# Eight-core decoder trunk: smaller tiles and another order of loads at the head, sample tables ahead of the x reloads, one denominator matmul

**Profiler page.** One profiled execution on the slowest core, in us unless ns is written; L12 is line 12 of the kernel. 1 busy time (PEld: TensorE's weight loads), 2 busy tenths in 40 slices (PEclk: granted clock), 3 DMA queues, 4 the chain that ended last, 5 costly groups with the idle time before them and its releaser, 6 DMA issues.

```text
span 3003.6 us, 58093 instructions; the slowest of 8 cores (2995.0 to 3003.6 us)
## 1 busy us (share of the span) xinstructions
PE 2889.6 (96%) x18922; PEld 1638.3 (55%) x18922; DVE 1322.2 (44%) x2773; ACT 1167.5 (39%) x2278; POOL 1233.7 (41%) x1322
## 2 busy tenths in 40 slices
PE   5999999989999999999999999998999999999999
PEld 2455556545676555555555555554565555555555
DVE  2532542442544532552453255345425624734643
ACT  4422532533535522532452253235235325424522
POOL 0733354254342733453263325424333532632632
PEclk9999999999999999999999999999899999999999
DMA  9454454555588674455346444459546556465563
GB/s 197 85 93 78 85 102 86 96 109 103 106 150 176 135 136 78 81 113 93 64 87 118 76 85 76 93 125 186 96 83 117 103 97 108 81 120 92 92 110 76
DMA packets 79602, 314.39 MB, mean 105 GB/s; under 512 B 18000, under 2 KB 38480, under 8 KB 50000
## 3 DMA queue, kind: packets, MB, share of 16 engines
q0 software_dynamic: 45024, 263.34, 50.2%
q1 hardware_dynamic: 34288, 47.34, 5.6%
HBM read 562.68 MB, written 19.15 MB: 194 GB/s over the span
## 4 chain that ended last, share of the span: by engine, by line
PE 87%; ACT 3%; issue 3%; SPq 2%; DVE 2%; DMA 1%; POOL 1%; ACTq 0%; DVEq 0%; POOLq 0%
PE ps L863 52%; PE ps L1033 13%; PE ps L1046 8%; PE ps L1001 4%; PE ps L965 4%; PE ps L924 1%; PE ps L900 1%; PE ps L955 1%; PE ps L874 1%; SPq L1522 1%; PE ps L948 1%; ACT ps L1100 1%; DMA yp<-tmp 1%; POOL bt L1449 1%; PE ps L1012 0%
## 5 line engine op out<-in xcount | busy, mean ns | idle before, releaser
L863 PE MATMUL ps<-xnT,ring 128*128 128x384 bf16 (+5 forms) x10320 | 1888.6, 330 | 44.5 <-DMA ring<-wp 13.9
L863 PEld LDWEIGHTS ps<-xnT,ring 128*128 128x128 bf16 x10320 | 967.4, 98 | 781.1 <-issue 110.5
L1369 DVE SCALAR_TENSOR_TENSOR tmp<-tmp,ps 128x384 f32<-128x384 f32 (+3 forms) x576 | 325.2, 566 | 834.9 <-ACT tmp L1178 591.1
L1178 ACT ACTIVATE tmp<-ps,BGH 128x384 f32<-128x384 f32 (+3 forms) x576 | 339.7, 590 | 820.4 <-PE ps L863 804.9
L1507 POOL TENSOR_TENSOR tmp<-tmp 128x384 f32<-128x384 f32 (+3 forms) x192 | 194.8, 1015 | 519.7 <-DVE tmp L1369 519.6
L1449 POOL TENSOR_TENSOR bt<-PAB,BIAS 128x512 bf16<-128x512 f32 x288 | 359.2, 1272 | 101.8 <-ACT PAB L1121 83.9
L1395 POOL DMA_DIRECT2D ring<-wp x240 | 136.1, 567 | 626.5 <-PE ps L889 240.3
L1033 PE MATMUL ps<-PAB,ring 128*128 128x384 bf16 (+3 forms) x1536 | 319.1, 330 | 1.7 <-DVE tmp L1196 1.4
L1046 PE MATMUL ps<-MBR,ring 128*128 128x384 bf16 (+3 forms) x1536 | 280.5, 332 | 2.2 <-DVE tmp L1383 2.1
L1507 POOL TENSOR_TENSOR MBR<-tmp 128x384 bf16<-128x384 f32 (+3 forms) x192 | 195.9, 1020 | 198.2 <-DVE tmp L1369 186.1
L1060 ACT ACTIVATE tmp<-ps 128x384 f32<-128x384 f32 (+3 forms) x208 | 100.7, 484 | 329.7 <-PE ps L863 327.1
(11 more groups left out here) (113 smaller groups left out, 2318.3 us busy)
## 6 DMA issues: line engine op xcount, KB each, us to landing
ring<-wp POOLq DMA_DIRECT2D x132, 1024.0 KB, 8.8
ring<-wp POOLq DMA_DIRECT2D x96, 1152.0 KB, 9.7
ring<-wp POOLq DMA_DIRECT2D x12, 512.0 KB, 5.0
xT<-xp SPq DMA_DIRECT2D x24, 192.0 KB, 11.5
xT<-xp SPq DMA_DIRECT2D x16, 256.0 KB, 22.7
sko<-ck SPq DMA_DIRECT2D x4, 960.0 KB, 9.8
svo<-cv SPq DMA_DIRECT2D x4, 960.0 KB, 13.9
VNW<-vnw SPq DMA_DIRECT2D x12, 256.0 KB, 7.3
```

Source lines behind the costliest of these rows:

```text
L863: mm = pe.matmul(out, w[:, k, c0:c0 + nc_], xnT[:, k, cols], start=(k == 0), stop=(k == NCH - 1))
L1178: act.activation(TMPS[tg.index][:, 0:tl.n], PSB[psg.index][:, 0:tl.n], AF.Tanh, bias=BGH[:, bcol:bcol + 1], scale=0.5).then_inc(up("tgh", ...
L1369: dve.scalar_tensor_tensor(tg[:, 0:n], tg[:, 0:n], 1.0, PSB[it["psa"].index][:, 0:n], op0=ALU.add, op1=ALU.mult).then_inc(up("tg", key), 1)
```

**Timings so far.**

- time, median of 3 runs: 3008.92 us (3004.67 to 3161.56)
- profiled execution, its own time: 3005.15 us
- span of its slowest core: 3003.6 us
- TensorE matmul busy: 2889.6 us, 96%
- VectorE, ScalarE, GpSimd busy: 1322.2, 1167.5, 1233.7 us
- granted TensorE clock, mean of the core: 0.989
- first matmul of keys in the halo, the tile of 3 and the tile of 4 blocks: at 24.14, 32.58 and 47.24 us
- TensorE without a stretch of waiting from: 52 us

**Computes.**

```python
xn = rmsnorm(x, norm_w)                        # 1024 channels
h = xn @ w_in                                  # 7936 columns, split in 12
q, k, v, z_a, gate_b, gate_c, h_b, z_b, u, v_c, z_c, g = split(h)
y_a = sink_attend(rmsnorm(q), rmsnorm(k), v)   # window 128, 8 q heads, 2 kv heads; sinks in the denominator
y_b = gate_b * causal_conv3(gate_c * h_b)      # 512 channels
y_c = u * (W_s[g] @ rmsnorm(v_c) + b_s[g])     # chunks of 128 positions, 4 groups
m = sum(sigmoid(g_i + b_i) * (silu(z_i) * y_i) @ w_out_i for i in a, b, c)
y = x + m @ w_o
# prompt: 2 x 8192 positions; sample: 128 x 8 positions, with 128 cached keys and values
# outputs: y of both, the last keys, values and conv rows of each layer, and v_c of the sample
```

**Modification.**

- Layer one of the first supertile is cut in tiles of 2, 2 and 3 blocks (before 3 and 4); layers two and three in tiles parted at block 5 (before at block 4, where layer three's first tile was down to one block). Layer four keeps its tiles.
- x comes in pairs of chunks: one DMA moves two of the eight 128-channel chunks.
- The keys' and values' weights are the first DMA on GpSimd's queue and wait for nothing; the four small constant tables follow them. The queries' weights wait for the first tile of x, the two pieces of branch B for the second and the third.
- In layer one of the first supertile, the last tile's keys and values come after the other tiles' queries. The table of position mixing and the second supertile's x are loaded from the ninth dense step on.
- The sample's bias tables are issued at the start of the layer, and the reloads of x (`owed`) from the ninth dense step on.
- The sample's softmax denominators over the cached keys are one matmul of 256 columns for each half of the heads, over a rearranged view, where there were 16 of 16 columns.

```diff
@@ -38,7 +38,7 @@
...
 STS = [
-    [[1, 2, 3], [4, 5, 6, 7]],
+    [[1, 2], [3, 4], [5, 6, 7]],
     [[8, 9, 10, 11], [12, 13, 14]],
@@ -121,7 +121,8 @@
...
-HALO_TILE = Tile(2, -HALO, [0])
+HALO_TILE = Tile(3, -HALO, [0])
+NPAIR = NCH // 2
@@ -204,22 +205,20 @@
...
-        lo = first_out - (L - l)
-        out = []
-        for least in (lo, lo + 1):
-            lst = []
-            for tl in tiles_of(si):
-                keep = [i for i, gb in enumerate(tl.blocks) if gb == "S" or gb >= least]
-                if keep:
-                    lst.append(Tile(tl.t, tl.c0 + 128 * keep[0], tl.blocks[keep[0]:]))
-            out.append(lst)
-        if (si, l) == (0, 0):
-            out[0].insert(0, HALO_TILE)
-        if (si, l) == (0, L - 1):
-            wide = out[1][-1]
-            halves = [Tile(1, wide.c0, wide.blocks[:2]), Tile(2, wide.c0 + 256, wide.blocks[2:], 1)]
-            out = [lst[:-1] + halves for lst in out]
-        return out
+        if si > 0:
+            return [tiles_of(si)] * 2
+        full = tiles_of(0)
+        if l == 0:
+            return [[HALO_TILE] + full, full]
+
+        def part(t, least, until, was):
+            return Tile(t, 128 * (least - 1), list(range(least, until)), was)
+        if l == L - 1:
+            halves = [part(1, 4, 6, 1), part(2, 6, 8, 1)]
+            return [[part(0, 3, 4, 0)] + halves, halves]
+        cut = 5
+        right = part(1, cut, 8, 2 if l == 1 else 1)
+        return [[part(0, l, cut, 1 if l == 1 else 0), right], [part(0, l + 1, cut, 1 if l == 1 else 0), right]]
...
@@ -273,13 +270,14 @@
...
             tag = ("xn", tl.t)
-            lag = 2 if tl.t == 0 else 3
+            lag = (1, 3, 9)[tl.t]
+            wide = 1 if tl.t == 2 else 0
             for c in range(NCH):
-                weave.after(lag + c // 2 * tl.t, squares[c], tag)
-                weave.after(lag + c // 2 * tl.t + tl.t, sums[c], tag)
-            weave.after(lag + 5 * tl.t, factor, tag)
+                weave.after(lag + c // 2 * wide, squares[c], tag)
+                weave.after(lag + c // 2 * wide + wide, sums[c], tag)
+            weave.after(lag + 5 * wide, factor, tag)
             for c in range(NCH):
-                weave.after(lag + (5 + c // 4) * tl.t, products[c], tag)
+                weave.after(lag + 5 * wide, products[c], tag)
@@ -298,6 +296,8 @@
...
                 do("cache", it)
+                if l == 0:
+                    do("bias", Item(si=si, sample=True))
@@ -351,24 +351,23 @@
...
             if (si, l) == (0, 0):
-                for tl in tiles_kv:
+                for tl in tiles_kv[:-1]:
                     kv_long(tl)
-                for tl in tiles:
+                for tl in tiles[:-1]:
                     q_long(tl)
-                weave.after(2, lambda: do("spatial", Item(small=False)))
+                kv_long(tiles[-1])
+                q_long(tiles[-1])
+                weave.after(2, lambda: do("consts", Item()))
             else:
...
                             q_long(full_tl)
-            while owed:
-                do("load", owed.pop(0))
             if l == 0 and sample:
-                do("bias", Item(si=si, sample=True))
                 do("spatial_load", Item(si=si))
             if l == 1 and si + 1 < len(STS) and si > 0:
-                for c in range(NCH):
+                for c in range(NPAIR):
                     do("load_home", Item(si=si + 1, tl=tiles_of(si + 1)[0], c=c, home="X", after=("xn", (si, 0, 0, NCH - 1))))
@@ -450,6 +449,13 @@
...
             for i, fn in enumerate(dense):
+                if i == 8:
+                    while owed:
+                        do("load", owed.pop(0))
+                    if (si, l) == (0, 0):
+                        do("wide_load", Item())
+                        for c in range(NPAIR):
+                            do("load_home", Item(si=1, tl=tiles_of(1)[0], c=c, home="X", after=None))
                 while begun < len(atts) and begun * (len(dense) - 4) <= (i - 2) * len(atts):
@@ -506,8 +512,8 @@
...
             piece_done(W["za"], it["ps"])
-            if sample and l == 0:
-                do("spatial", Item(small=True))
+            if (si, l) == (0, 0) or sample and l == 0:
+                do("spatial", Item(small=sample))
             do("keep_kv", Item(si=si, l=l, lp=prompt_cols // 128, tl=tiles_kv[-1]))
...
@@ -644,8 +650,8 @@
...
                 for tn in tiles_of(si + 1):
-                    for ec in range(8):
-                        owed.append(Item(si=si + 1, tl=tn, c=ec, after=("res", (si, l, tiles[-1].t, ec))))
+                    for pair in range(NPAIR):
+                        owed.append(Item(si=si + 1, tl=tn, c=pair, after=("res", (si, l, tiles[-1].t, 2 * pair + 1))))
     weave.all()
...
@@ -940,13 +946,14 @@
...
                             tp = dict(tile_position=(0, 64)) if par == 1 else {}
-                            for which in range(2):
-                                oap = pso[64 * par:64 * par + 64, 256 * which:256 * which + 256].rearrange("p (c q) -> p c q", c=2)
-                                pe.matmul(oap, Ve[:, slot + 1, kv, 0:64] if which == 0 else ONESB[:, 0:64], new[:, par::2, :],
-                                          start=True, stop=False, skip_group_check=True, **tp)
-                                for nn in range(NSEQ):
-                                    mm = pe.matmul(oap[:, :, nn * TS:(nn + 1) * TS], CV[:, nn, pr] if which == 0 else ONESB[:, 0:64],
-                                                   old[:, nn, par::2, :], start=False, stop=(nn == NSEQ - 1), skip_group_check=True, **tp)
+                            oap, den = [pso[64 * par:64 * par + 64, 256 * i:256 * i + 256].rearrange("p (c q) -> p c q", c=2) for i in range(2)]
+                            pe.matmul(oap, Ve[:, slot + 1, kv, 0:64], new[:, par::2, :], start=True, stop=False, skip_group_check=True, **tp)
+                            for nn in range(NSEQ):
+                                pe.matmul(oap[:, :, nn * TS:(nn + 1) * TS], CV[:, nn, pr], old[:, nn, par::2, :],
+                                          start=False, stop=(nn == NSEQ - 1), skip_group_check=True, **tp)
+                            pe.matmul(den, ONESB[:, 0:64], new[:, par::2, :], start=True, stop=False, skip_group_check=True, **tp)
+                            mm = pe.matmul(den.rearrange("p c (n t) -> p c n t", n=NSEQ), ONESB[:, 0:64], old.rearrange("p n g t -> p g n t")[:, par::2, :, :],
+                                           start=False, stop=True, skip_group_check=True, **tp)
                     else:
...
@@ -1396,17 +1404,17 @@
...
             consts = [(BD64, bd64_d), (IDENTB, ident_d), (TRI, tri_d), (BDM, bdm_d)]
-            for i, (dst, src) in enumerate(consts):
-                pool.dma_start(out=dst[:], in_=src).then_inc(up("constp", "all" if i == len(consts) - 1 else i, 16), 16)
             for what, it in steps[:NSLOTS]:
-                if it["k"] == 0:
+                if it["k"] == 1:
                     q.wait_ge(*at("x_in0_3", 0))
-                elif it["k"] == 1:
+                elif it["k"] == 2:
                     q.wait_ge(*at("x_in1_3", 0))
                 elif it["k"] == 3:
-                    q.wait_ge(*ring_at(1))
+                    q.wait_ge(*at("x_in2_3", 0))
                 fetch(it)
-            pool.dma_start(out=WMT[:], in_=wspt_d.rearrange("l p (g t) -> p l g t", g=4)).then_inc(up("wspl", 0, 16), 16)
+                if it["k"] == 0:
+                    for i, (dst, src) in enumerate(consts):
+                        pool.dma_start(out=dst[:], in_=src).then_inc(up("constp", "all" if i == len(consts) - 1 else i, 16), 16)
             for what, it in steps[NSLOTS:]:
@@ -1419,6 +1427,9 @@
...
                         pool.tensor_copy(Ve[:, 0, :, 0:64], Vb[:, l, :].rearrange("p (k f) -> p k f", k=2)).then_inc(up("prev_v", (si, l)), 1)
+
+                elif what == "wide_load":
+                    pool.dma_start(out=WMT[:], in_=wspt_d.rearrange("l p (g t) -> p l g t", g=4)).then_inc(up("wspl", 0, 16), 16)
...
@@ -1511,27 +1522,27 @@
             q = Once(sp, sems)
             def load(it):
-                tl, c = it["tl"], it["c"]
+                tl, cc = it["tl"], slice(2 * it["c"], 2 * it["c"] + 2)
                 if tl is HALO_TILE:
-                    sp.dma_start(out=HOME["M"][:, c, :], in_=xp[:, c, 0:128]).then_inc(up("xh_in2_%d" % c, 0, 16), 16)
+                    sp.dma_start(out=HOME["M"][:, cc, :], in_=xp[:, cc, 0:128]).then_inc(up("xh_in3_%d" % it["c"], 0, 16), 16)
...
-            for it in first[:2 * NCH]:
+            for it in first[:2 * NPAIR]:
-            for it in first[2 * NCH:]:
+            for it in first[2 * NPAIR:]:
...
```

More of the change, by code:

```diff
@@ L259, in order_of_work @@
     for tl in [HALO_TILE] + tiles_of(0):
-        for c in range(NCH):
+        for c in range(NPAIR):
             do("load", Item(si=0, tl=tl, c=c, after=None))
-    for c in range(NCH):
```

(32 more changed lines are left out.)

**Predicted.** The prediction took TensorE, busy 96% of the span, to set the end, through its own time and few long idle stretches. Terms: +12 - 4 - 15 - 10 - 19 = -36 us, giving 2973 us, range 2960 to 2992.

**After the run.** Run time went down by 1.3%.

The changed kernel takes 2967.3 and 2968.7 us (2968.0 from here on), beside 3008.9 for the kernel before: a ratio of 0.987 (95% interval 0.9848 to 0.9893), 41 us less. The profiled execution has a span of 2965.6 us on its slowest core.

A forecast was written before the change was run, and what follows sets the result against it.

The forecast's parts named there:

- The sample's table: Sample's first attention: its table load, put ahead of 24 x reloads, ends a 15.4 us wait; clock gives some 4 more: -19 us.
- The denominators: In the sample, 256 matmuls of 16 columns, busy 11.9 us, become 16 wider ones of about 2: -10 us.
- The price of small tiles: Layer one's projections: 256 + 256 + 384 columns for 384 + 512 cost 0.020 us more for each of 576 weights: +12 us.
- The head: First 60 us: weights first and small tiles start steady work some 6 us sooner, with 9 us already done: -15 us.
- Layers two and three: Projections there: the new tile widths give back 2 us in layer two and about 2 in layer three, -4 in the sum.
- The strongest way to the other side: Head's bytes decide alone, small tiles cost beyond busy time, x reloads delay weights 15 us at each turn: about 3025 us.

**Why the sum was right and three of its terms were not.**

**The measured outcome.** The change takes 41 us off (3008.9 to 2968.0). Its largest single cause is that the sample's bias tables are issued ahead of the reloads of x: with tables and reloads alone put back, TensorE stood 14.9 us for the table at the sample's first attention, that stage took 115.4 us instead of 100.6, and the kernel 2983.9 to 2987.8 us. The single denominator matmul comes next (with the narrow ones alone put back, 5.6 us more in three sample layers and 3.2 in the first, the kernel 10 to 13). The keys' weights in front bring z_a of layer one from 129.3 us to 123.0, both with two tiles in layer one. The new tiles are worth 9 net: 2976.9 us with the old tiles of layers one to three against 2968.0. By the median of the cores' spans, in which the spread of the cores counts least, the four, in this order, are worth 17.1, 11.8, 6.0 and 6.1 us (the tables, the denominators and the tiles put back alone, the keys' weights on top of the tiles), 41 in all where the kernels differ by 39.7; on the slowest core the keys' weights show as 1.4 only (2978.3 against 2976.9, one execution).

**The sample's table, forecast 19 us.** It was forecast that a load queued behind 24 reloads holds the first attention 15.4 us, and that the clock after the wait gives some 4 more. Right in mechanism; the stage measured 15, the time of the whole kernel 16 to 20. In the 44 us from the attention on the clock rose from 0.83 to 1.00, as said. The load had been late in its issue, not in its bytes: the reloads hold the queue as long as before (one of them 13.6 us), only with nothing urgent behind them.

**The denominators, forecast 10 us.** It was forecast that 256 matmuls of 16 columns, busy 11.9 us, give way to 16 wide ones of about 2. The stages gave 8.8 us and the whole kernel 10 to 13, so the size holds, but part of it is not the matmuls: a group of them went from 2.44 to 1.51 us, 7.4 us for the eight groups. The wide ones are busy 4.4 us and not 2, and the narrow ones of the kernel before were priced with the first layer's, which ran at a clock of 0.83.

**The price of small tiles, forecast 12 us.** This step failed. It took busy time over count as the cost of one matmul, as the words on busy time beside the page before also have it, 0.128 us at 256 columns, 0.180 at 384 and 0.235 at 512, so that every further tile cost 0.020 for each piece of weights. That is wrong. In these numbers the tail of a burst's last matmul is spread over the eight of the burst. What a matmul costs in a stream is the step from burst to burst. From the kernel before:

```profile
534.14 1.03 PE L1046 MATMUL ps<-MBR,ring 128*128 128x256 bf16 x8
535.01 0.27 PE L874 MATMUL ps<-xnT,ONESB 128*128 128x256 bf16 x1
...
546.61 1.89 PE L1046 MATMUL ps<-MBR,ring 128*128 128x512 bf16 x8
548.34 0.38 PE L874 MATMUL ps<-xnT,ONESB 128*128 128x512 bf16 x1
...
560.35 0.61 PE L863 MATMUL ps<-xnT,ring 128*128 128x128 bf16 x8 [0.76 <-DVE KTe L1219]
560.79 0.22 PE L889 MATMUL ps<-bt,BD 128*128 128x128 bf16 x1
```

Eight matmuls of 256 columns step by 535.01 - 534.14 = 0.87 us, 0.109 each, and eight of 512 by 1.73, 0.216 each, though their groups are busy 1.03 and 1.89. The Trainium skill says the same of the full clock ("TensorE: Matmul & The Clock Gate", section "Wait — 56ns, not 53.3ns?"): columns over 2.4 GHz and about 2.5 ns, which is 0.109 and 0.216; the trace agrees. The Trainium skill also warns that the busy share of matmuls is no good measure of how close a kernel is to its limit, since they are pipelined ("Perfetto Trace Analysis", section "Identifying the Most-Contended Engine"); here the same holds for busy time over count, 0.128 against a step of 0.109. So one more tile costs 2 x 0.109 - 0.216 = 0.002 us for each of 576 pieces, about 1 us. And yet three tiles in layer one cost 13 us in the whole (2989.9 against 2976.9, both with layers two and three parted at block 4): 6.0 us up to z_a, where TensorE idles 2.9 us more (attention comes three times ahead of GpSimd's product, by up to 1.4 us), 2.8 up to the output projection, and some us at the turns, where the cores spread more than that. The number was near, its reason was wrong; about half of the 6.0 is seen as idle time, what makes up the rest is not shown.

**The head, forecast 15 us.** This step failed as well. It was said that small tiles let keys, values and queries go ahead while the last tile of x is still under way, with steady work 6 us sooner and 9 us of it done. The keys' weights in front brought 6.3 (with two tiles; with three it was not tried), the small tiles cost 6.0: with two tiles z_a comes at 123.0 us, with three at 129.0 to 129.3. The last tile of x had landed at 38.8 us, but its first keys came at 53.0. Stringing the norm less did not help: in one piece, its products held VectorE, TensorE waited 4.1 us for the queries, and z_a came at 130.5. From 14 us on the changed kernel's chain of waits that ended last holds no transfer up to z_a, where the kernel before had its keys' weights (10.1 us from 13.9 on). So behind the halo's x it isn't the bytes that set this head, but the norm, keys and queries of each tile through ScalarE, TensorE and VectorE. That a third tile is slow because it is one more such chain is argued, not shown, and which link would have to give was not found.

**Layers two and three, forecast 4 us.** This step failed by its size: they gave 20 (with their tiles alone put back at block 4 the kernel took 2989.9 us instead of 2968.0, and layers two to four 20 us more). It was priced as matmul time, of which there is none: by their steps, 0.055 us for 128 columns (0.44 us for the eight in the lines above), 0.109 for 256, 0.163 for 384 (1.30 us for eight) and 0.216 for 512, 128 + 512 and 256 + 384 cost the same. What went is waiting and its clock: of the 20 us, 12 are idle time and 8 busy time of the same matmuls, most of it at the lower clock. With a tile of one block, the stretch around layer three's start has 8.4 us idle instead of 4.5, and the mean granted clock is 0.93 instead of 1.00, which makes the same matmuls busy 87.9 us instead of 81.4. The waits are small and many (3.2 us on GpSimd, 1.8 and 1.8 on ScalarE, 0.8 on VectorE), two of them where projections of one block are over while ScalarE and VectorE are still at the other tile's norm and at the keys.

**Why the total held.** Layer one was forecast at -3 (12 - 15) and came out 3.6 us longer; layers two to four were forecast at -4 and came out 16.5 shorter; the sample was forecast at -29 and came out 24 shorter. The misses cancel, and 2973 against 2968 is luck in part. The strongest way to the other side, reloads that delay weights at the turns, isn't seen: the first turn took 106.9 us against 108.2 before, the second 100.6 against 118.2. Its other part was half right: z_a of layer one comes no sooner than before (129.3 us against 128.5), and small tiles cost more than their matmuls.

**What to carry to other kernels.**

Price a matmul by the step between bursts in the timeline, not by busy time over count: what a finer tiling costs or gives is then almost only in waits, and here the smallest tile made the most of them, since the other engines' time shrinks less than TensorE's: from 384 columns to 128 eight matmuls went from 1.30 us to 0.44, ScalarE's instruction behind them from 0.49 to 0.28. A small wait early in a stage may be paid twice, once idle and once in the clock of what follows. Put loads that an engine needs next ahead of those that nobody needs yet on the same queue; it was the largest part here, and no stage shows a price for it.

**What the runs showed of the hardware.**

Matmuls of 16 columns step by 0.032 to 0.036 us in a run of 16 (0.51 and 0.58 us from the first to what comes next), about five times the 0.007 that 16 columns would take at 2.4 GHz, so that it isn't the columns that set the step; each has a weight load of its own, and the runs do not part the two. Joining 16 of them into one of 256 columns over a four-dimensional view costs 4.4/16 = 0.275 us in busy time, the same as the plain 256-column form beside it (0.276): the strided view costs TensorE nothing that is seen.

A granted clock at its lower level, 1.2 GHz, follows stretches of small waits too, not only the long ones: with layers two and three parted at block 4 the clock around layer three's start fell three times, 0.93 as a mean of 96 us, though no single wait was over 3.2 us. With the new tiles, whose longest wait there is 1.5 us, it stays at 1.00.
